# PEER experts: where the sum of an iteration is added from PSUM to the residual

### What does this kernel compute?

```python
# per block of 128 tokens; 8 heads, the best 16 of 128*128 experts each
eidx = ...                          # (128 tokens, 8 heads, 16) indices of experts
g = jax.nn.softmax(top_s, axis=-1)
ue = peer_u[eidx]                   # rows of 1024 f32
ve = peer_v[eidx]
act = gelu(einsum('td,thkd->thk', xc, ue))
out = einsum('thk,thkd->td', g * act, ve)
h = h + out
```

### Which lines change?

An iteration is now written as eight pairs rather than four quarters of two pairs, with the same order of dot products, diagonals and routing. For iterations 6 to 30 the addition no longer stands at the end: VectorE goes on with the next iteration, and adds the sum behind its second pair and the first part of the routing. Iterations 0 to 5 and 31 add at their own end, as before. The loops are cut otherwise: each block of tokens has its first iteration outside the loop, since the addition of the one before goes to another block, and one or more iterations outside at the end.

```diff
         def for_all_iterations(eng, body, enter=None, leave=None):
...
             for i in range(PH):
                 body(0, i)
-            loops = [(PH, I_QUERY)] + [(b * PH, PH) for b in range(2, NT - 1)] + [((NT - 1) * PH, PH - 2)]
+            loops = [(PH + 1, 4)] + [(b * PH + 1, PH - 2) for b in range(2, NT)]
             for first, count in loops:
+                body(0, first - 1)
                 with eng.Fori(0, count // 2) as rr:
...
+            def add_sum(r, i):
+
+                dve.wait_ge(row_free, r * PTOP + (PTOP * (i + 1) + RING))
+                pair = i % 2 if i >= I_QUERY else 0
+                blk = resid[:, i // PH, :].rearrange("p (h c) -> p h c", h=2)
+                dve.wait_ge(acc_free, r + (i + 2))
+                dve.tensor_tensor(blk, banks[:, 4 + 2 * pair:6 + 2 * pair, :], blk, ALU.add).then_inc(acc_free, 1)
+
             def experts(r, i):
...
-                    if q == 0:
+                    if j == 1:
                         dve.wait_ge(r_in, r + (i + 2))
                         dve.nop(nofuse=True)
                         route_keys()
-                    if q == 1:
+                    if j == 3:
                         link.upto(link.count)
                         route_pairs()
+                    if j == 1 and i > I_QUERY:
+                        add_sum(r, i - 1)
+                    if j == 3:
                         route_experts((i + 1) % 2, r + (i + 2))
...
-                dve.wait_ge(row_free, r * PTOP + (PTOP * (i + 1) + RING))
-                pair = i % 2 if i >= I_QUERY else 0
-                blk = resid[:, i // PH, :].rearrange("p (h c) -> p h c", h=2)
-                dve.wait_ge(acc_free, r + (i + 2))
-                dve.tensor_tensor(blk, banks[:, 4 + 2 * pair:6 + 2 * pair, :], blk, ALU.add).then_inc(acc_free, 1)
+                if i < I_QUERY or i == ITERS - 1:
+                    add_sum(r, i)
```

More of the change, by code:

```diff
@@ L358, in build, with gelu_groups @@
         block = ctx.enter_context(nc.Block())
-        def gelu_groups(i, q):
-            return [[k] for k in range(4 * q, 4 * q + 4)] if i == ITERS - 1 and q == 3 else [[4 * q, 4 * q + 1], [4 * q + 2, 4 * q + 3]]
+        def gelu_groups(i, j):
+            return [[2 * j], [2 * j + 1]] if i == ITERS - 1 and j >= 6 else [[2 * j, 2 * j + 1]]
         def for_all_iterations(eng, body, enter=None, leave=None):
@@ L968, in experts @@
                                scores[:, bass.ds((r + (i + 1)) * (2 * NKEY), 2 * NKEY)], ACT.Copy).then_inc(r_in, 1)
-                for q in range(4):
-                    for ks in gelu_groups(i, q):
+                for j in range(PTOP // 2):
+                    q = j // 2
+                    for n_gelu, ks in enumerate(gelu_groups(i, j)):
                         act.wait_ge(dot_done, r * PTOP + (i * PTOP + ks[-1] + 1))
                         act.activation(gel[:, ks[0]:ks[-1] + 1], dots[:, ks[0]:ks[-1] + 1], ACT.Gelu).then_inc(gel_done, 1)
-                    if q == 1:
+                    if j == 3:
                         act.wait_ge(r_max, r + (i + 2))
@@ L976, in experts @@
                                        accum_out=gstat[:, 1:2]).then_inc(r_exp, 1)
[L977 to L984, removed]
+                    if j % 2 == 1:
+                        if i < I_QUERY:
+                            side(4 * i + q)
+                        elif i < I_QUERY + PH:
+                            h = i - I_QUERY
+                            if q in (1, 2):
+                                side_query_out(r, h, q - 1)
+                            if q in (0, 1):
+                                split_weights2(r, U_QUERY2 + q, wq2_in[q], h)
             for_all_iterations(act, experts)
@@ L1400, in experts @@
                     dve.wait_ge(xn_ready, NT if i else 1)
-                for q in range(4):
-                    for n_gelu, ks in enumerate(gelu_groups(i, q)):
+                for j in range(PTOP // 2):
+                    q = j // 2
+                    for n_gelu, ks in enumerate(gelu_groups(i, j)):
                         for k in ks:
@@ L1410, in experts @@
                                                      accum_out=dots[:, k:k + 1]).then_inc(dot_done, 1)
-                        dve.wait_ge(gel_done, r * 8 + (8 * i + 2 * q + n_gelu + 1))
-                        if q == 0 and n_gelu == 0:
+                        dve.wait_ge(gel_done, r * 8 + (8 * i + j + max(0, j - 6) * (i == ITERS - 1) + n_gelu + 1))
+                        if j == 0:
                             dve.wait_ge(r_done, r + (i + 1))
@@ L1422, in experts @@
                         route_keys()
-                    if q == 1:
+                    if j == 3:
                         link.upto(link.count)
                         route_pairs()
+                    if j == 1 and i > I_QUERY:
+                        add_sum(r, i - 1)
+                    if j == 3:
                         route_experts((i + 1) % 2, r + (i + 2))
[L1427 to L1430, removed]
-                dve.wait_ge(row_free, r * PTOP + (PTOP * (i + 1) + RING))
-                pair = i % 2 if i >= I_QUERY else 0
-                blk = resid[:, i // PH, :].rearrange("p (h c) -> p h c", h=2)
-                dve.wait_ge(acc_free, r + (i + 2))
-                dve.tensor_tensor(blk, banks[:, 4 + 2 * pair:6 + 2 * pair, :], blk, ALU.add).then_inc(acc_free, 1)
+                    if j % 2 == 1:
+                        if i < I_QUERY:
+                            side(4 * i + q)
+                        elif i < I_QUERY + PH and q >= 2:
+                            side_scores_out(r, i - I_QUERY, q - 2)
+                if i < I_QUERY or i == ITERS - 1:
+                    add_sum(r, i)
             for_all_iterations(dve, experts, lambda rr: link.enter(rr, 2 * ROUTE_LINKS), link.leave)
```

### Where does the old version spend its time?

One profiled execution on the slowest core, in us unless ns is written; L12 is line 12 of the kernel. 1 busy time (PEld: TensorE's weight loads), 2 busy tenths in 40 slices (PEclk: granted clock), 3 DMA queues, 4 the chain that ended last, 5 costly groups with the idle time before them and its releaser, 6 DMA issues.

```text
span 1948.1 us, 18739 instructions
## 1 busy us (share of the span) xinstructions
PE 1573.2 (81%) x4844; PEld 896.2 (46%) x4844; DVE 1389.6 (71%) x3352; ACT 413.4 (21%) x817; POOL 796.5 (41%) x618
## 2 busy tenths in 40 slices
PE   5989999987888895888888887776766777767787
PEld 4867888783444452444445443332222233323332
DVE  4179944347888768777777787776776777777777
ACT  3333333322444211111111111111111111111111
POOL 2432444414333645554444443343433344443342
PEclk9999999988999997999989997888888888888889
DMA  3221322379989886999999999998989899999998
GB/s 116 88 75 65 97 88 96 123 268 375 375 327 355 334 341 248 366 372 372 382 374 385 384 384 403 373 386 340 387 358 380 351 382 383 373 384 386 368 386 344
DMA packets 94141, 602.63 MB, mean 309 GB/s; under 512 B 10352, under 2 KB 12784, under 8 KB 28528
## 3 DMA queue, kind: packets, MB, share of 16 engines
q0 software_dynamic: 73728, 536.90, 68.8%
q1 hardware_dynamic: 20336, 64.88, 9.5%
HBM read 599.65 MB, written 2.10 MB: 309 GB/s over the span
## 4 chain that ended last, share of the span: by engine, by line
PE 31%; DVE 27%; issue 25%; POOL 7%; DMA 6%; ACT 3%; DVEq 1%; POOLq 0%; SPq 0%
PE banks L729 26%; DVE arena L1408 10%; POOL w_lo L1003 5%; DMA arena<-in_uv,eidx 5%; DVE ireg L1417 3%; POOL arena L1060 2%; ACT kiT L972 1%; PE banks L661 1%; DVE tokmaj L1408 1%; DVE maskreg L1408 1%; PE banks L490 1%; PE banks L491 1%; PE banks L492 1%; DVE ireg L1377 1%; DVE kiT L1380 1%
## 5 line engine op out<-in xcount | busy, mean ns | idle before, releaser
L729 PE MATMUL banks<-arena,ireg 128*128 128x512 f32 x2048 | 1017.0, 655 | 312.4 <-DVE ireg L1417 312.3
L1060 POOL DMA_INDIRECT arena<-in_uv,eidx x512 | 562.6, 1099 | 767.7 <-PE banks L729 631.1
L729 PEld LDWEIGHTS banks<-arena,ireg 128*128 128x128 f32 x2048 | 422.1, 211 | 878.9 <-issue 535.4
L1408 DVE CUSTOM_DVE_ANT_0 arena<-arena,tokmaj 128x1024 f32<-128x1024 f32 x288 | 341.1, 1220 | 18.0 <-issue 14.8
L972 ACT ACTIVATE kiT<-kiT 128x2 f32<-128x2 f32 (+1 forms) x258 | 52.5, 203 | 1110.5 <-DVE kiT L1408 1110.5
L1003 POOL TENSOR_TENSOR w_lo<-arena,w_hi 128x1024 fp32r<-128x1024 f32 x61 | 148.3, 2432 | 237.2 <-ACT w_hi L757 237.2
L1417 DVE TENSOR_SCALAR ireg<-cst,kiT 128x128 f32<-128x128 f32 x512 | 177.8, 405 | 93.3 <-ACT kiT L972 87.7
L1435 DVE TENSOR_TENSOR arena<-banks,arena 128x1024 f32<-128x1024 f32 x32 | 39.2, 1225 | 170.7 <-PE banks L729 170.7
L490 PE MATMUL banks<-x_hi,w_hi 128*128 128x512 f32 x328 | 128.8, 393 | 0.0
L492 PE MATMUL banks<-x_hi,w_lo 128*128 128x512 f32 x328 | 127.7, 389 | 0.0
L491 PE MATMUL banks<-xn_lo,w_hi 128*128 128x512 f32 x328 | 127.7, 389 | 0.0
(11 more groups left out here) (194 smaller groups left out, 1757.5 us busy)
## 6 DMA issues: line engine op xcount, KB each, us to landing
arena<-in_w_units SPq DMA_DIRECT2D x105, 512.0 KB, 3.4
arena<-in_uv,eidx POOLq DMA_INDIRECT x512, 9.4
arena<-in_x SPq DMA_DIRECT2D x4, 512.0 KB, 7.6
arena<-in_x SPq DMA_DIRECT2D x1, 2048.0 KB, 12.5
out_h<-arena SPq DMA_DIRECT2D x1, 1536.0 KB, 5.3
vreg<-in_keys_t SPq DMA_DIRECT2D x8, 128.0 KB, 9.2
arena<-in_rows SPq DMA_DIRECT2D x1, 512.0 KB, 13.3
kreg<-in_rows SPq DMA_DIRECT2D x1, 512.0 KB, 11.7
```

What stands on the lines that cost most here:

```text
L729: ins = pe.matmul(banks[:, 4 + 2 * pair + s, :], diag[:, k % DIAGS, :], slots[:, slot(k), D + s * 512:D + (s + 1) * 512], start=(k == 0), ...
L1060: pool.indirect_dma_start(slots[:, slot(k), :], None, uv, bass.IndirectOffsetOnAxis(eidx[:, i % 2, k:k + 1], 0)).then_inc(row_in[slot(k)], 16)
L1408: dve.tensor_tensor_reduce(out=dotjunk(i, k), in0=slots[:, slot(k), 0:D], in1=token, scale=1.0, scalar=0.0, op0=ALU.mult, op1=ALU.add, acc ...
```

### How fast was the old version?

| | |
|---|---|
| median of 3 runs | 1946.96 us (1946.84 to 1948.05) |
| profiled execution | 1949.94 us, span 1948.1 us |
| TensorE matmuls, busy | 1573.2 us (81%) |
| VectorE, busy | 1389.6 us (71%) |
| GpSimd, busy | 796.5 us (41%) |
| indirect gathers (L1060) | 512, 536.90 MB in all, 9.4 us from issue to landing |
| the add from PSUM (L1435) | 32 of 1225 ns, 170.7 us idle before them in all, for TensorE |
| DMA over the span | 309 GB/s |

### What was predicted before the run?

VectorE and TensorE loops were taken to share the bound, DMA setting the limit afterwards. Of 64 us DMA idleness some 70% returns, 45 us (37 late, 8 earlier), from 1946.96 to 1902 us, range 1884 to 1926.

### Did it help?

New time over old: 0.9766, so faster.

| | before | after |
|---|---|---|
| median, same chip | 1947.51 us (1946.84 to 1956.15, 4 runs) | 1904.05 us (1901.48 to 1905.56, 4 runs) |
| ratio | | 0.9766, 95% interval 0.9736 to 0.9795 |
| profiled execution | 1949.94 us | 1905.17 us |
| VectorE, busy | 1389.6 us | 1391.2 us |
| idle before the additions, for TensorE | 170.7 us | 39.6 us |

What follows compares the result with a forecast made beforehand.

Steps and rivals of the forecast that it cites:

- The wait and where it went: At each iteration's end: VectorE's 6.33 us idle for TensorE leaves its path, 1.22 us addition moved, about 3.3 us used.
- The new limit: After the change the DMA engines' gathers set the limit: 16.8 MB an iteration, 40.0 us, where late iterations take about 43.5.
- the rate of 420 GB/s: DMA engines' rate nearly always, taken for an iteration's 16 rows of 16.8 MB: 40.0 us.
- The 43.5 us put down for late iterations: Time a late iteration was said to take before the change, beside 40.0 us for its gathers.
- The 48 us of late DMA idleness: DMA engines idle 48 us in the 600 us from 1300 on, at shares of 0.88 to 0.95.
- The term for the deferral: Late iterations: about 2.5 us regained in each of 15, 37 us.
- The 8 us of the earlier iterations: Ten earlier iterations: under 1 us regained in each, 8 us, from 16 us of DMA idleness in the 450 us before 1300.
- The way in which it might have lost time: Routing ahead of row 8 makes the DMA gap; addition delays routing 1.22 us in 25 iterations: 1977 us; slower, chance 0.03.
- my forecast of the place: VectorE's moved loops: no gaps at iterations 18, 20, 22, 26, 28 before; about 4.7 us at 19, 21, 27, 29 after.

### Why was the prediction right in its time and incomplete in its reasons?

**The main cause of the 43 us: VectorE no longer waits for TensorE at the end of an iteration, and a stall after jumps back in a loop went away beside it.** The forecast of 1902 us (1884 to 1926) met the measured 1904.05 us, but it named only the first of the two. With the new loops alone and every addition at its old place the kernel took 1923.0 us, beside 1944.87 us for the kernel before. From the first gather of iteration 14 to that of iteration 31 the traces have 758.5 us before, 740.4 us with the new loops alone and 715.3 us with the whole change: 18 us for the loops and 25 us for the deferral on top of them, of 43. The medians give 22 us to the loops and leave 21 to the deferral, and the ratio of the kernel with the new loops alone (0.9911, interval 0.9877 to 0.9946) allows 11 to 24 us for the loops; so both parts are shown, and their sizes only to within some us.

**The wait and where it went: right.** The prediction said that the 6.33 us of idleness before the addition were on the path, that the 1.22 us addition itself was only moved, and that part of the gain would be lost to rows that had not landed. Idle time of VectorE before the additions fell from 170.7 to 39.6 us in all, what is left being that of the seven which were not moved, in iterations 0 to 5 and 31. VectorE's busy time stayed (1389.6 and 1391.2 us). Its waits for rows between 1300 and 1860 us are 61.1 us, where there had been none. With only every second addition deferred and the loops as before the kernel took 1933.73 us beside 1944.87 us, some 11 us less, about half of the 25 us. TensorE's clock explains little of the gain: the mean granted clock was 0.914 before and 0.926 after, but the experts' matmuls took 655 and 648 ns each, and from 1300 to 1860 us 669 and 665 ns.

**The new limit: right in kind, mis-sized.** It said that the gathers would set the limit. With rows a quarter narrower (half of v left out) the kernel before fell only to 1925.71 us, and from iteration 14 to 31 it took 758.3 us beside 758.5; the changed kernel fell to 1837.7 us, and from 715.3 to 683.5 us over that stretch. So the kernel before was not bound by DMA in its late iterations, and in the changed kernel the gathers are in the path. But the rate of 420 GB/s, hence 40.0 us an iteration, holds for single windows only. In the changed kernel three late windows of 100 us have DMA shares of 0.99 to 1.00 at 403 to 406 GB/s. The long windows of the kernel before said it already: 385 GB/s at a share of 0.95 is 405 at full share, and an iteration's 16.78 MB then take 41.4 us. Iterations 24 to 28 of the changed kernel take 42.0 to 42.7 us. The 43.5 us put down for late iterations was too low as well: from iteration 14 to 30 they took 44.6 us on average, mainly because of three long ones. Both figures were too low, by 1.4 and 1.1 us, so the room between them came out nearly the same by luck, 3.2 in place of 3.5 us.

**The 48 us of late DMA idleness: this step failed.** The prediction put all of it down to the wait at the end of iterations, at 2.5 us regained in each of 15. In truth three of the iterations were some 5.5 us longer for another reason: VectorE stood still 4.61 to 4.75 us after each jump back in the loop over 16 to 23. With 72 empty instructions (they only add to a semaphore for which nothing waits) put into VectorE's stream ahead of that loop the three were gone, and iterations 18 to 23 took 11.6 us less. The row with a DMA share of 0.88 from 1300 to 1400 us contained one, and ought to have raised the question why it was lower than the others. The deferral itself brought 25 us over 17 iterations, about 1.5 us each, not 2.5. The term for the deferral was too large, the term for the stall was missing, and by luck they made up for each other. That most of the idle time of the DMA engines would go was right: from 1300 to 1800 us it fell from 43 to 9 us.

**The 8 us of the earlier iterations: not shown.** From the first gather of iteration 7 to that of 14 the changed kernel took 5.8 us less than before, but the kernel with the new loops alone, without any deferral, took 10.9 us less. The kernel before with 72 empty instructions at the end of iteration 14, which has the same work up to there, took 6.2 us less (325.2 in place of 331.4 us). This stretch varies by itself as much as the effect.

**The way in which it might have lost time: it did not come.** A gain of nothing because the gap belongs to the routing would have shown as 1977 us. The transfers do still fall off once an iteration, but to 233 GB/s over 4 us, where it was 59, and with the new loops alone 66. So the deferral is what fills it; that it does so by the earlier start of the routing, as the prediction said, fits this and is not shown by itself.

**What the stall is.** With the 72 empty instructions in the kernel before, and nothing else changed, the gaps vanished from iterations 18, 20 and 22 and came up at 26 and 28 (4.79 and 4.62 us). With 200 put into that of the changed kernel they came up at 19, 21, 27 and 29 (5.47 to 6.01 us). So whether a loop stalls depends on where its code lies in VectorE's stream. The kernel before had packets of the instruction queue of DMA while its stalled loop ran, 4 in each of the windows 1300 to 1350 and 1400 to 1450 us; the changed kernel had none from 1350 to 1500 us. With the 72 instructions the packets moved with the gaps: none from 1300 to 1500 us, then 4 from 1650 to 1700 us and 3 from 1750 to 1800 us. The Trainium skill, in "Runtime: NRT & Kernel Launch", section "Instruction fetch mechanics", says that a taken branch whose target isn't in the current window of two pages forces a DMA fetch before execution goes on. The traces agree with it in that the gaps stand right behind jumps back and come with instruction packets. Which places stall, and which don't, no run here settles: my forecast of the place was borne out for three of the four loops that were moved, and failed for one. Only VectorE's code was moved by itself; the new loops re-cut every engine's, and they brought some 4.5 us from iteration 14 to 31 beyond what iterations 18 to 23 gained, whose cause is open.

### What carries over to other kernels?

An engine that ends each round by waiting for another should first start the next round, if the buffers are double, and do the closing work once the wait has long been met; the gain is then cut off by the next limit, here the gathers, which a run with narrower rows shows. When a change also moves code or re-cuts a loop, run the re-cut alone: here it was 18 of the 43 us in the traces, and would have been credited to the idea. Compare iteration with iteration before averaging; three that take 49 us among others at 43.4 have a cause of their own. When a time stays the same, look at the trace all the same: with 72 empty instructions put in three stalls had gone, two had come, and the median said 1945.1 beside 1944.88 us.

### What did the runs show of the hardware?

- Behind a jump back in a loop VectorE stood still for 0.3 us at most in some loops, and for 4.5 to 6.0 us (3.00 us once) in others with the same instructions, by the place of the code alone.
- The price of such a stall depends on the slack: 3.9 us (11.6 us for three) where VectorE was in the path, about 2 us (7.9 us for four) where it waited for gathers anyway.
- The DMA engines' share says less than the bytes: at shares of 0.96 to 0.99 the gathers moved 338 to 383 GB/s for 12 us of one iteration of the changed kernel, and 416 to 428 GB/s in other windows of 4 us.
- 200 empty instructions with a semaphore increment each held VectorE up for 18.82 us, some 0.09 us apiece. 72 of them ahead of a wait for TensorE disappeared in it: the idle time there was 6.78 us with them and 6.52 us without, and the iteration took 42.9 beside 43.2 us.
